# Expert weights of a two-layer model read in runs of 16 and 8 KB per partition instead of 2 and 4 KB

**Profiler page.** The page is one execution under the profiler, slowest core; times in us unless marked ns, Lnnn a source line. Parts: engine busy times, 40 slices in busy tenths (PEclk is TensorE's granted clock), DMA queues, the critical chain, the costliest instruction groups (busy, mean ns, idle before and its releaser), DMA issues.

```text
span 2194.7 us, 20943 instructions
## 1 busy us (share of the span) xinstructions
PE 2023.5 (92%) x8189; PEld 1134.5 (52%) x8189; DVE 836.5 (38%) x1456; ACT 293.9 (13%) x544; POOL 359.7 (16%) x387
## 2 busy tenths in 40 slices
PE   5999999999999999999999999999887888897575
PEld 3433334444446864687555599997432333333232
DVE  3488856011430242013695144545232332221124
ACT  2100000000210001102212243330200000000001
POOL 1344431000000000000000357640021111111020
PEclk9999999999999999998999999999999999999798
DMA  6221212313344444521110899616289999999994
GB/s 225 77 77 39 77 39 77 115 39 115 102 153 141 152 153 153 185 77 39 39 53 1 350 411 408 268 39 230 83 298 380 342 383 382 384 388 383 357 365 180
DMA packets 180476, 425.61 MB, mean 194 GB/s; under 512 B 9304, under 2 KB 26013, under 8 KB 180253
## 3 DMA queue, kind: packets, MB, share of 16 engines
q1 hardware_dynamic: 165408, 393.86, 48.8%
q0 software_dynamic: 8192, 22.16, 2.8%
q10 hardware_dynamic: 6781, 8.27, 1.1%
HBM read 335.83 MB, written 88.43 MB: 193 GB/s over the span
## 4 chain that ended last, share of the span: by engine, by line
PE 88%; issue 4%; DMA 4%; DVE 2%; ACT 1%; DVEq 0%; SPq 0%; POOLq 0%; ACTq 0%; POOL 0%
PE pb L572 51%; PE pb L1643 12%; PE pb L802 10%; PE pb L1657 5%; DMA arena<-in_w_gate_dram 3%; PE pb L715 2%; PE pb L2151 1%; PE pb L2163 1%; PE pb L1637 1%; PE pb L808 1%; ACT arena L563 1%; PE pb L1712 1%; DMA arena<-in_x_dram 1%; PE pb L604 0%; PE pb L1650 0%
## 5 line engine op out<-in xcount | busy, mean ns | idle before, releaser
L572 PE MATMUL pb<-arena 128*128 128x512 f32 (+1 forms) x3072 | 1084.0, 515 | 9.5 <-DVE arena L2544 3.1
L572 PEld LDWEIGHTS pb<-arena 128*128 128x128 f32 x3072 | 583.6, 191 | 505.4 <-issue 462.6
L1643 PE MATMUL pb<-arena 128*64 128x512 f32 x1216 | 295.1, 641 | 62.7 <-issue 57.6
L1643 PEld LDWEIGHTS pb<-arena 128*64 128x64 f32 x1216 | 107.9, 147 | 243.9 <-issue 243.9
L802 PE MATMUL pb<-arena 128*128 128x128 f32 x2016 | 232.0, 277 | 0.9 <-DVE arena L1342 0.9
L802 PEld LDWEIGHTS pb<-arena 128*128 128x128 f32 x2016 | 229.1, 193 | 2.4 <-DVE arena L1342 1.3
L1515 POOL TENSOR_TENSOR arena<-arena,sm 128x512 f32<-128x512 f32 x12 | 12.3, 1042 | 898.2 <-DMA arena<-decay_rows 898.2
L1657 PE MATMUL pb<-arena 128*64 128x512 f32 x608 | 138.8, 597 | 19.8 <-issue 18.7
L1796 DVE TENSOR_TENSOR arena<-pb,sm 128x512 f32<-128x512 f32 x38 | 26.3, 691 | 297.3 <-PE pb L1637 290.9
L2605 DVE SCALAR_TENSOR_TENSOR arena<-pb,st,arena 128x256 f32<-128x256 f32 x32 | 15.5, 483 | 249.7 <-PE pb L572 249.7
L1594 POOL DMA_DIRECT2D expert_rows<-arena x68 | 34.9, 514 | 379.6 <-issue 345.1
(11 more groups left out here) (420 smaller groups left out, 1433.7 us busy)
## 6 DMA issues: line engine op xcount, KB each, us to landing
expert_rows<-arena SPq DMA_DIRECT2D x6, 12288.0 KB, 77.1
arena<-in_w_gate_dram SPq DMA_DIRECT2D x32, 2048.0 KB, 20.4
arena<-in_w_up_dram SPq DMA_DIRECT2D x32, 2048.0 KB, 20.4
arena<-in_w_down_dram SPq DMA_DIRECT2D x32, 2048.0 KB, 20.6
arena<-in_w_in_dram SPq DMA_DIRECT2D x16, 2048.0 KB, 8.0
arena<-in_w_ff_dram SPq DMA_DIRECT2D x16, 2048.0 KB, 8.3
arena<-in_w_mod_dram SPq DMA_DIRECT2D x12, 2048.0 KB, 12.9
arena<-in_w_out_dram SPq DMA_DIRECT2D x4, 2048.0 KB, 10.9
```

The lines of the kernel that those rows point to most:

```text
L572: l = nc.tensor.matmul(o, lhs[i], rhs[i], start=(i == 0), stop=(i == n - 1))
L1643: l = nc.tensor.matmul(PB[2 + s][64 * h:64 * h + 64, :].rearrange("p (g n) -> p g n", g=2), XG[s][:, k % 4, 64 * (k // 4):64 * (k // 4) + 64],
```

**Old kernel.**

| what | value |
| --- | --- |
| time, median of 3 runs | 2198.43 us (2194.53 to 2198.77) |
| the profiled execution | 2196.42 us, span 2194.7 us |
| TensorE busy | 2023.5 us (92% of the span) |
| VectorE, ScalarE, GpSimd busy | 836.5, 293.9, 359.7 us |
| weight loads of the experts | 96 of 2048 KB, median 20.4 to 20.6 us from issue to landing |
| DMA packets | 180476, of which 180253 under 8 KB |

**Computes.**

```
def moe_ffn(h, w_group, b_group, w_router, b_router, w_gate, w_up, w_down):
    ...
    el = (xf @ w_router + b_router)          # 36 columns with the group's
    ...
    def expert_block(args):
        xb, e = args
        hid = jax.nn.silu(xb @ w_gate[e]) * (xb @ w_up[e])
        return hid @ w_down[e]
    ...
x = x + mod_x[5] * moe_ffn(modulate(rmsnorm_2(x, norm2_g), mod_x[3], mod_x[4]), ...)
```

**Modification.** Partition p now holds features 8p to 8p + 7 of gate and up, which lie side by side in memory (16 KB in one run), and of down the features 2q and 2q + 1 of each half (8 KB in one run). The router's weights, the scale and shift vector, the rows for the router's transposes, the gated rows and the hidden rows take the same order, by strided operands of instructions that were there before. No instruction is added or dropped, and the bytes moved are the same.

```
+        by_eight = lambda x: x.rearrange("p (q c) -> p c q", c=KD)
...
-                l = nc.tensor.matmul(PB[g % 4][:, i:i + 1], modb[:, D + P * i:D + P * i + P], ident[:, 0:1], start=True, stop=True)
+                vec = by_eight(modb[:, D * (1 + i // KD):D * (2 + i // KD)])[:, i % KD]
+                l = nc.tensor.matmul(PB[g % 4][:, i:i + 1], vec, ident[:, 0:1], start=True, stop=True)
...
-                        l = nc.tensor.transpose(PB[g % 4][:, c * P:(c + 1) * P], res[:, k, (4 * i + c) * P:(4 * i + c + 1) * P], ident)
+                        l = nc.tensor.transpose(PB[g % 4][:, c * P:(c + 1) * P], by_eight(res[:, k])[:, 4 * i + c], ident)
...
-            unit_src = lambda m, e: (a[names3[m]][0][e] if isinstance(e, int) else a[names3[m]][0][bass.ds(e, 1)].rearrange(
-                "o d n -> (o d) n")).rearrange("(k p) n -> p k n", p=P)
-            slot_view = lambda i, m: at(W_SLOT[i], 16).rearrange("p (k n) -> p k n", k=8 if m < 2 else 4)
+            one = lambda m, e: a[names3[m]][0][e] if isinstance(e, int) else a[names3[m]][0][bass.ds(e, 1)].rearrange(
+                "o d n -> (o d) n")
+            unit_src = lambda m, e: (one(m, e).rearrange("(p k) n -> p k n", p=P) if m < 2 else
+                                     one(m, e).rearrange("(h q c) n -> q h c n", h=2, c=2))
+            slot_view = lambda i, m: (at(W_SLOT[i], 16).rearrange("p (k n) -> p k n", k=KD) if m < 2 else
+                                      at(W_SLOT[i], 16).rearrange("p (h c n) -> p h c n", h=2, c=2))
...
-                return STT(HB[s], TB[s], 0.5, PB[2 + s][:, 256 - o:512 - o], ALU.mult, ALU.mult)
+                pairs = lambda x: x.rearrange("p (q c) -> p c q", c=2)
+                return STT(HB[s].rearrange("p (c q) -> p c q", c=2), pairs(TB[s]), 0.5, pairs(PB[2 + s][:, 256 - o:512 - o]),
+                           ALU.mult, ALU.mult)
...
-                nc.scalar.activation(xm[k], res[:, k], ACT.Copy, scale=st[:, 4, k:k + 1]).then_inc(sem("xm_ready"), 1)
+                nc.scalar.activation(xm[k].rearrange("p (c q) -> p c q", c=KD), by_eight(res[:, k]), ACT.Copy,
+                                     scale=st[:, 4, k:k + 1]).then_inc(sem("xm_ready"), 1)
...
-            wr_src = lambda w: a[w][0].rearrange("(k p) n -> p k n", p=P)
+            wr_src = lambda w: a[w][0].rearrange("(p k) n -> p k n", p=P)
```

**Outcome.** Run time went down by 0.8%.

The kernel takes 2180.28 us (median of 4 runs, 2178.67 to 2181.55) against 2198.6 us before: ratio 0.992, interval 0.9903 to 0.9938. It is 18.3 us faster, about half of the 34 us forecast, and inside the range.

The account below looks back on a forecast made before the run. The experts' stage was taken to be bound by reading weights, with DMA engines busy throughout. Savings of 18 us in four periods and 16 us in single-block experts, 34 us, less 1 us for strided operands, gave 2165 us, range 2142 to 2195.

Parts of the forecast that it names:

- the 34 us forecast: Experts' stage: 18 us saved over four periods of four blocks plus 16 us over some eight single-block experts.
- the cost of a packet: Experts' weight reads: 2 KB packets about 91 ns, 4 KB 163 ns; an expert's read falls from 16.9 to about 14.7 us.
- some 20 ns of every packet: Weight reads: estimated part of each packet's engine time that doesn't depend on its size.
- The period of four blocks: Experts' stage, four blocks and three experts' weights: 4.5 of 53.9 us saved, 18 us over four periods.
- TensorE's 47.4 us as the floor: Period of four blocks: TensorE needs 11.8 us a block at full clock, so the period can fall only to 47.4 us.
- Experts with one block: Experts' stage outside the four periods: some eight single-block experts save about 2 us each, 16 us.
- The 386 GB/s: Experts' stage, about 1600 to 2160 us: rate of the DMA engines, busy throughout, before the change.
- The strided operands: They feed the same few instructions; 1 us counted for the router's transposes and copies.
- The other side: Experts' stage: memory, not packets, holds the engines; 3% on ten periods' reading gives 2212 us; slower by over 0.2%: 0.10.
- a rate that stays: Part of the other side: engines are held by memory, so the rate stays at 386 GB/s or falls.
- rows that wait behind large packets: Part of the other side: the rows' 2 KB packets wait behind 16 KB ones.

**Why the direction was right and the size was not.**

**Main cause.** Packets of 16 KB for gate and up instead of 2, and of 8 KB for down instead of 4, let the weights of the experts be read faster, and reading sets the pace of that stage: the DMA engines moved 410 instead of 388 GB/s between 1960 and 2010 us (402 instead of 384 between 1800 and 2000 us). The new read alone, with every operand as before, took 2176.89 us against 2197.9 us: 21.0 us. It is the number of packets and not the order of the addresses: the same rows in the same order, cut into as many packets as before, gave 389 GB/s and 2198.61 us.

**The step that was mis-sized: the cost of a packet.** The prediction put it at "some 20 ns of every packet" that don't depend on its size, and so at 2.2 us for an expert. It had taken the cost of a 4 KB packet from stores of zeros (163 ns) and set the reads' mean against it. With all reads in 4 KB packets, the weights' queue spent 41.4 engine-us on a MB, which is 169 ns for a 4 KB read. In the same sum this gives 90 ns for a 2 KB packet and some 11 ns that don't depend on size: nearly half of the 20 ns came from taking the price in the other direction. The runs with fewer packets show about the smaller value: 14 ns of engine time saved for each packet between 2560 and 1536 packets for an expert, and 8 ns between 1536 and 512. With 4 KB for all the kernel took 2186.74 us, so that 14.8 of the read's 21.3 us were there after half of the packets were gone.

Not all of the engine time saved became time. From 43.7 to 40.1 engine-us for a MB, an expert's 6.29 MB save 1.4 us on 16 engines; from 388 to 410 GB/s they go from 16.2 to 15.3 us, 0.9 us. In the same stretch the DMA share went from 1.04 to 1.01: about 0.5 us of what was saved had overlapped other packets. The Trainium skill, DMA: Bandwidth & Descriptors, in "Why small descriptors are slow (HBM only)", has a fixed overhead of about three cycles for each packet, which at that page's 850 MHz would be an estimated 3.5 ns. The runs agree that there is a cost for each packet, and show 14 and 8 ns saved.

**The period of four blocks.** In the middle of the stage four blocks and three experts' weights form a period, four times over. Forecast: 4.5 of 53.9 us saved in each, 18 us in all, with TensorE's 47.4 us as the floor. Measured: 51.9 and 52.0 us for two of them, and 206.4 instead of 212.7 us for all four (1757.99 to 1970.70 before, 1757.86 to 1964.26 after): 6.3 us. Here the forecast of 34 us for the stage, which gained 23.6, came out too large. The floor was right and never reached: with half of the weights read and TensorE's work unchanged, blocks followed one another every 11.84 us and the kernel took 2120.58 us. The missing time is the read's rate, not TensorE.

**Experts with one block.** Forecast: 16 us, some eight of them at 2 us each. Outside the four periods the stage gained 23.6 - 6.3 = 17.3 us, but that the two agree is luck. By the kernel's plan of blocks 19 experts with one block lie there, and one with three; together they gained some 0.9 us each, about the 0.9 us by which an expert's read became shorter. Eight of the 19 and the one with three blocks stand ahead of the periods, where 149.07 us (1608.92 to 1757.99) became 142.74 us (1615.12 to 1757.86). Behind the periods, three blocks went from 17.0 to 15.6 us each, and the last seven from 91.1 us (start of the first to start of the last, 2063.01 to 2154.13) to 83.9 us (2052.88 to 2136.77), 1.2 us each. The 386 GB/s that the prediction took for the whole stage hold between 1900 and 2000 us; between 1600 and 1800 us it was 352 to 359.

**The strided operands.** Forecast: 1 us, for the router's transposes and copies. Measured with the read left as before: 3.7 us (2201.57 against 2197.9 us). The transposes and copies cost nothing that ends last; the copies took twice as long (1137 to 2139 ns) beside the chain. The transposes' weight loads went from 143 to 192 ns but lie under matmuls of 275 ns. The forecast passed over the 16 one-column matmuls, which have little work but their weight loads: 3.47 us became 7.50. The Trainium skill, SBUF — State Buffer, in "Door 1", says that consecutive accesses within one 16-byte line run at full bandwidth and that four float32 can be strided over for free. The trace agrees for a stride of eight float32: a weight load went from 192 to 334 ns.

**The other side.** Neither a rate that stays nor rows that wait behind large packets, the two ways in which the change could have lost, made the kernel slower. The rows did wait (a 128 KB read of rows took a median of 8.6 us from issue to landing instead of 5.9), but they are asked for four blocks ahead. At one place it showed: ahead of the last seven blocks a store of rows ends the chain's wait, and it took 7.34 us instead of 5.07.

**The sum.** About 21 us from the read, where some 34 were forecast, and about 3.5 us back from the operands, where 1 was forecast, come close to the 18.3 us measured.

**What to carry to other kernels.**

Where DMA engines are busy all the time, let a partition read its weights as one run: choose which features lie on a partition so that memory is contiguous, and put the same permutation into strides elsewhere. More than half of the gain came by 4 KB here (14.8 of 21.3 us). Take what a packet costs from transfers in the same direction: the 6 ns between a 4 KB store and a 4 KB read made the packet's fixed cost nearly twice too large here. Look for strided operands that become weights of short matmuls on the chain: there the load is most of the cost.

**What the runs showed of the hardware that was not expected.**

The DMA engines of one core moved 410 GB/s with weights in 16 and 8 KB packets, nearly all of it read, and 399 GB/s with 4 KB ones, close to the 411 of the 4 KB stores. The Trainium skill, DMA: Bandwidth & Descriptors, "Where 436 GB/s comes from", lets about 358 GB/s of memory bind such transfers, half of the 716 GB/s that it has two cores share. In these windows of a program on one core every rate was above it, and the measurement decides.

A stride of two float32, in PSUM and SBUF, cost VectorE nothing in the hidden rows' product (421 ns before and after), while a stride of eight doubled ScalarE's copy. And TensorE's granted clock fell behind the one-column matmuls in some executions with contiguous loads too (0.75 between 1510 and 1515 us, 1.00 in the profile before): one profiled execution doesn't tell whether a change caused that.
